# The seam between expert trips: next trip's tokens turned in chunk 11, its first gate/up matmuls placed in chunk 13

### What is the reference?

```python
D_MODEL, N_EXPERTS, TOP_K, D_FF_EXPERT = 1024, 8, 2, 3584
def moe_swiglu(x, g, w_router, w_eg, w_eu, w_ed):
    hf = rms_norm(x, g).reshape(-1, D_MODEL)
    top_v, top_i = lax.top_k((hf @ w_router).astype(jnp.float32), TOP_K)
    gates = jax.nn.softmax(top_v, axis=-1)
    combine = jnp.einsum('tk,tke->te', gates, jax.nn.one_hot(top_i, N_EXPERTS, dtype=jnp.float32))
    y = jnp.zeros_like(hf)
    for e in range(N_EXPERTS):
        he = jax.nn.silu(hf @ w_eg[e]) * (hf @ w_eu[e])
        y = y + combine[:, e:e + 1] * (he @ w_ed[e])
    return x + y.reshape(x.shape)
```

### Which lines change?

The next trip's tokens are gathered (turned) at the end of chunk 11 rather than around the last turn. Both halves of the next trip's gate/up for chunk 0 move into chunk 13, ahead of and behind its turn. ScalarE splits both token halves right behind the silu of chunk 13 and runs the next trip's first silu in that chunk; VectorE does the same with `xe_lo` and the next trip's first `he`. Before the loop these pieces stand once for trip 0.

```diff
             with pe.Fori(0, n_trips) as trip:
...
-                pe.wait_ge(xe_ready, trip * 2 + 1)
-                gate_up(0, 0)
-                pe.wait_ge(xe_ready, trip * 2 + 2)
-                gate_up(0, 1)
                 for ch in range(NCH):
                     if ch + 1 < NCH:
-                        gate_up(ch + 1, 0)
+                        gate_up(trip, ch + 1, 0)
                         turn(ch)
-                        gate_up(ch + 1, 1)
+                        gate_up(trip, ch + 1, 1)
                     else:

+                        with pe.If(trip < n_trips - 1):
+                            pe.wait_ge(xe_ready, trip * 2 + 3)
+                            gate_up(trip, NCH, 0)
+                        turn(ch)
+                        with pe.If(trip < n_trips - 1):
+                            pe.wait_ge(xe_ready, trip * 2 + 4)
+                            gate_up(trip, NCH, 1)
+                    down(ch)
+                    if 1 <= ch <= KT_D:
+                        back(trip, ch - 1)
+                    if ch == SCATTER_AT + 1:
                         with pe.If(trip < n_trips - 1):
                             pe.wait_ge(PT_ready, trip + 2)
                             gather(trip + 1, 0)
-                        turn(ch)
-                        with pe.If(trip < n_trips - 1):
                             gather(trip + 1, 1)
-                    down(ch)
...
             with act.Fori(0, n_trips) as trip:
                 for ch in range(NCH):
-                    act.wait_ge(used, trip * (2 * NCH) + DENSE + 2 * ch + 2)
-                    act.activation(silu_g[:], bank[ch % 2][:, 0:CH], ACT.Silu).then_inc(esilu_ready, 1)
+                    if ch > 0:
+                        silu(trip, ch)
...
                         with act.If(trip < n_trips - 1):
                             xe_split((trip + 1) * 2, 0)
+                            xe_split((trip + 1) * 2, 1)
...
                         with act.If(trip < n_trips - 1):
-                            xe_split((trip + 1) * 2, 1)
                             expert_hi(trip, ch + 2, 0)
+                            silu(trip, NCH)
+                            expert_hi(trip, ch + 2, 1)
                             expert_hi(trip, NCH, 2)
-                            expert_hi(trip, ch + 2, 1)
...
             with dve.Fori(0, n_trips) as trip:
                 for ch in range(NCH):
-                    dve.wait_ge(esilu_ready, trip * NCH + ch + 1)
-                    dve.tensor_tensor(he[:], silu_g[:], bank[ch % 2][:, CH:2 * CH], ALU.mult).then_inc(he_ready, 1)
+                    if ch > 0:
+                        gated(trip, ch)
...
                         with dve.If(trip < n_trips - 1):
                             xe_rest((trip + 1) * 2, 0)
+                            xe_rest((trip + 1) * 2, 1)
                     dve.wait_ge(heT_hi_ready, trip * NCH + ch + 1)
...
                         with dve.If(trip < n_trips - 1):
-                            xe_rest((trip + 1) * 2, 1)
                             expert_lo(trip, ch + 2, 0)
+                            gated(trip, NCH)
+                            expert_lo(trip, ch + 2, 1)
                             expert_down_lo(trip, NCH)
-                            expert_lo(trip, ch + 2, 1)
...
```

More of the change, by code:

```diff
@@ L701, in back, with gate_up @@
                 pe.matmul(out[:, 0:T], oe_lo[:, P * k:P * k + P], PT[:, :], start=False, stop=True).then_inc(y_done, 1)
-            with pe.Fori(0, n_trips) as trip:
[L704 to L713, removed]
+            def gate_up(trip, ch, h):
+                n = DENSE + 2 * ch + h
+                pe.wait_ge(split, trip * (2 * NCH) + n + 1)
+                for k in range(4):
+                    kk = 4 * h + k
+                    last = mm3(bank[ch % 2][:, :], (xe_hi[:, kk * P:kk * P + P], xe_lo[:, kk * P:kk * P + P]),
+                               (w_hi[n % RING][:, 512 * k:512 * k + 512], w_lo[n % RING][:, 512 * k:512 * k + 512]),
+                               kk == 0, kk == KT_D - 1)
+                last.then_inc(used, 1)
+            pe.wait_ge(xe_ready, 1)
+            gate_up(0, 0, 0)
+            pe.wait_ge(xe_ready, 2)
+            gate_up(0, 0, 1)
+            with pe.Fori(0, n_trips) as trip:
                 def turn(ch):
@@ L747, in _ @@
                             gather(trip + 1, 0)
-                        turn(ch)
-                        with pe.If(trip < n_trips - 1):
                             gather(trip + 1, 1)
-                    down(ch)
-                    if 1 <= ch <= KT_D:
-                        back(trip, ch - 1)
                     if ch == TURN_AT:
@@ L1059, in xe_split, with silu @@
                 act.copy(xe_hi[:, 512 * h:512 * h + 512], bank[4 + h][:, :]).then_inc(xe_hi_ready, 1)
+            def silu(trip, ch):
+                act.wait_ge(used, trip * (2 * NCH) + DENSE + 2 * ch + 2)
+                act.activation(silu_g[:], bank[ch % 2][:, 0:CH], ACT.Silu).then_inc(esilu_ready, 1)
             xe_split(0, 0)
             xe_split(0, 1)
+            silu(0, 0)
             with act.Fori(0, n_trips) as trip:
                 for ch in range(NCH):
-                    act.wait_ge(used, trip * (2 * NCH) + DENSE + 2 * ch + 2)
-                    act.activation(silu_g[:], bank[ch % 2][:, 0:CH], ACT.Silu).then_inc(esilu_ready, 1)
+                    if ch > 0:
+                        silu(trip, ch)
                     if ch == SCATTER_AT:
@@ L1499, in expert_down_lo, with gated @@
                                   ALU.subtract).then_inc(d_split, 1)
+            def gated(trip, ch):
+                dve.wait_ge(esilu_ready, trip * NCH + ch + 1)
+                dve.tensor_tensor(he[:], silu_g[:], bank[ch % 2][:, CH:2 * CH], ALU.mult).then_inc(he_ready, 1)
             expert_lo(0, *FIRST_UNITS[3])
@@ L1505, in _ @@
             expert_down_lo(0, 1)
+            gated(0, 0)
             with dve.Fori(0, n_trips) as trip:
                 for ch in range(NCH):
-                    dve.wait_ge(esilu_ready, trip * NCH + ch + 1)
-                    dve.tensor_tensor(he[:], silu_g[:], bank[ch % 2][:, CH:2 * CH], ALU.mult).then_inc(he_ready, 1)
+                    if ch > 0:
+                        gated(trip, ch)
                     if 2 <= ch + 1 < NCH:
```

### What did one profiled run look like?

The page is one execution under the profiler, slowest core; times in us unless marked ns, Lnnn a source line. Parts: engine busy times, 40 slices in busy tenths (PEclk is TensorE's granted clock), DMA queues, the critical chain, the costliest instruction groups (busy, mean ns, idle before and its releaser), DMA issues.

```text
span 1620.1 us, 22323 instructions
## 1 busy us (share of the span) xinstructions
PE 1541.4 (95%) x7942; PEld 1295.8 (80%) x7942; DVE 1244.1 (77%) x1293; ACT 982.9 (61%) x1093; POOL 87.9 (5%) x85
## 2 busy tenths in 40 slices
PE   6997999999978989999999999999999999999998
PEld 5986999999945868878878877877887887887886
DVE  6995545446775468888888888888888888888886
ACT  6564443345453356677676676667667667667674
POOL 1001010012210000000000000000000000000000
PEclk8998999999977979999999999999999999999999
DMA  8930345445360169989988989898998998998992
GB/s 335 178 114 26 130 144 182 157 143 185 129 218 1 53 233 353 355 329 354 356 330 350 357 329 353 346 369 322 339 364 336 342 366 323 348 353 343 343 356 108
DMA packets 64322, 431.39 MB, mean 266 GB/s; under 512 B 7861, under 2 KB 10165, under 8 KB 13712
## 3 DMA queue, kind: packets, MB, share of 16 engines
q1 hardware_dynamic: 57312, 412.38, 67.3%
q0 software_dynamic: 3616, 12.28, 3.2%
q10 hardware_dynamic: 3344, 6.05, 1.1%
HBM read 422.55 MB, written 9.14 MB: 266 GB/s over the span
## 4 chain that ended last, share of the span: by engine, by line
PE 86%; DVE 5%; issue 4%; ACT 3%; DMA 1%; POOL 1%; ACTq 0%; DVEq 0%; POOLq 0%
PE bank L332 25%; PE bank L334 25%; PE bank L333 25%; PE bank L370 3%; PE bank L718 2%; ACT w_hi L1015 1%; DVE w_lo L1401 1%; PE bank L354 1%; PE bank L700 1%; PE bank L701 1%; PE bank L588 1%; DVE oe_lo L1543 0%; DVE d_lo L1498 0%; PE bank L674 0%; PE bank L614 0%
## 5 line engine op out<-in xcount | busy, mean ns | idle before, releaser
L1401 DVE TENSOR_TENSOR w_lo<-land,w_hi 128x2048 fp32r<-128x2048 f32 x224 | 504.0, 2288 | 109.8 <-ACT w_hi L1015 108.8
L1015 ACT CAST w_hi<-land 128x2048 fp32r<-128x2048 f32 x224 | 417.5, 1912 | 3.5 <-issue 3.5
L332 PE MATMUL bank<-w_hi,xe_hi 128*128 128x512 f32 x896 | 365.7, 408 | 0.6 <-DVE xe_lo L1487 0.6
L333 PE MATMUL bank<-w_lo,xe_hi 128*128 128x512 f32 x896 | 355.2, 396 | 0.0
L334 PE MATMUL bank<-w_hi,xe_lo 128*128 128x512 f32 x896 | 354.5, 396 | 0.0
L1018 ACT CAST d_hi<-land 128x2048 fp32r<-128x2048 f32 x112 | 214.2, 1913 | 125.3 <-PE bank L334 125.3
L1498 DVE TENSOR_TENSOR d_lo<-land,d_hi 128x2048 fp32r<-128x2048 f32 x112 | 256.7, 2292 | 24.2 <-ACT d_hi L1018 18.0
L334 PEld LDWEIGHTS bank<-w_hi,xe_lo 128*128 128x128 f32 x896 | 168.8, 188 | 40.9
L332 PEld LDWEIGHTS bank<-w_hi,xe_hi 128*128 128x128 f32 x896 | 168.7, 188 | 34.8 <-issue 1.0
L333 PEld LDWEIGHTS bank<-w_lo,xe_hi 128*128 128x128 f32 x896 | 169.2, 189 | 33.1
L332 PE MATMUL bank<-d_hi,heT_hi 128*128 128x512 f32 x448 | 179.1, 400 | 5.5 <-DVE heT_lo L1520 5.5
(11 more groups left out here) (241 smaller groups left out, 2151.5 us busy)
## 6 DMA issues: line engine op xcount, KB each, us to landing
land<-in_w_expert SPq DMA_DIRECT2D x336, 1024.0 KB, 5.4
land<-in_w_dense SPq DMA_DIRECT2D x54, 1024.0 KB, 4.9
rel_rows<-rb POOLq DMA_DIRECT2D x1, 3072.0 KB, 36.0
bias<-rel_rows ACTq DMA_DIRECT2D x4, 512.0 KB, 4.7
X<-in_x SPq DMA_DIRECT2D x4, 288.0 KB, 5.7
out_y<-X SPq DMA_DIRECT2D x2, 576.0 KB, 2.8
Us<-in_state POOLq DMA_DIRECT2D x1, 1088.0 KB, 9.8
out_conv_s<-Us POOLq DMA_DIRECT2D x1, 1088.0 KB, 8.6
```

The lines of the kernel that those rows point to most:

```text
L332: pe.matmul(out, w[0], x[0], start=start, stop=False)
L333: pe.matmul(out, w[0], x[1], start=False, stop=False)
L1015: act.copy(w_hi[n % RING][:], land[(DENSE + u) % LAND][:]).then_inc(hi_done, 1)
L1401: dve.tensor_tensor(w_lo[n % RING][:], land[slot][:], w_hi[n % RING][:].bitcast(F32), ALU.subtract).then_inc(split, 1)
```

### What were the times without the change?

| what | value |
|---|---|
| time of the profiled execution / its span | 1621.87 us / 1620.1 us |
| granted clock of TensorE, mean | 0.97 |
| busy: PE, DVE, ACT | 1541.4, 1244.1, 982.9 us (95%, 77%, 61%) |
| L1401 `w_lo` (DVE), L1498 `d_lo` (DVE) | 2288, 2292 ns each |
| L1015 `w_hi`, L1018 `d_hi` (ACT) | 1912, 1913 ns each |
| L1078 `heT_hi` (ACT), L1520 `heT_lo` (DVE) | 375, 418 ns each |
| L1096 `oe_hi` (ACT), L1543 `oe_lo` (DVE) | 692, 742 ns each, x14 in the trips with a successor |
| last seam: the first transpose of `gather` on PE starts, behind chunk 12's down product | 1477.51 us |
| 12 matmuls of a gate/up half, started every 0.23 us | 2.8 us |
| PE waits in 583 to 1608 us: L718 for `he` of L1509 | 14.0 us in 12 times, longest 1.3 us |
| PE waits in 583 to 1608 us: L332 for `heT_lo` of L1520 | 5.5 us in 8 times, longest 1.1 us |

### What was predicted before the run?

TensorE bounds the expert trips, stopping only at seams, for VectorE. Reordering without removing VectorE work gives 2.3 + 0.1 + 3.6 = 6.0 us idle per seam against 3.0, +21 us over seven: 1643 us, range 1626 to 1660.

### Faster or slower?

Change in run time: +1.5%.

The kernel became slower: 1644.95 us (median of 4, 1644.33 to 1648.31) against 1621.58 us, a ratio of 1.0147 (95% interval 1.0134 to 1.0161). The profiled execution has a span of 1643.8 us, 23.7 us longer than before, with a mean granted clock of 0.966.

The account below looks back on a forecast made before the run.

Parts of the forecast that it names:

- The first new wait: Ahead of the next trip's gate/up half 0, TensorE free at 1477.5 waits about 2.3 us for `xe_lo`, ready near 1479.8.
- The second new wait: At the next trip's down product, TensorE, done by 1494.5, waits about 3.6 us for the first `heT_lo`, near 1497.6.
- its 1.3 us: At the seam, half 1 ends near 1485.7 and the next silu starts near 1487.0.
- the sum had 8.24: VectorE's list from the second `w_lo` to the first `heT_lo`: 6.04 us as before, plus 2.2 for the `d_lo`.
- the late turn: Last turn follows half 0's 12 matmuls (2.8 us), near 1482.6 where it was 1479.19; VectorE idles meanwhile, awaiting `heT_lo`.
- The sum: Per seam 2.3 + 0.1 + 3.6 = 6.0 us idle against 3.0: +3.0 us, +21 us over seven, 1643 us.
- a fall of the clock behind the gap: A granted clock falling behind the 3.6 us gap at the down product would add time; no size given.
- The other side: VectorE runs far enough ahead that no wait returns: 1621.9 - 21 = 1601 us; faster by over 0.2% has chance 0.16.
- the three old waits: TensorE's seam waits before: 1.08 us last `he`, 0.64 `heT_lo`, 1.28 next trip's first `he`; 3.0 us per seam, 21 in all.

### Why was the prediction right, and where it was off?

**The main cause.** Forecast were 1643 us, measured 1644.95. The change moved TensorE's work ahead of what VectorE could deliver, without making VectorE's list shorter. TensorE waits 2.21 us at each seam for the tokens' remainder, which stands behind the second weight unit of the next trip, and 2.54 us at the trip's first down product, which stands behind five more entries of that list (a weight unit, a down unit, the two halves of `oe_lo` and another down unit); before, the three waits for `he` and `heT_lo` were 3.0 us. The order of the work makes up 10.8 us and the clock that falls at the new gaps 11.8, together 22.6 of the 23.7 us by which the profiled execution is longer. With two units moved on both lists, one behind the tokens and one into the 4.7 us in which VectorE idled, the same matmul order took 1602.45 us, 42.5 us less than the change and 19.2 less than the kernel before.

**The first new wait: right.** Forecast were 2.3 us ahead of the next trip's first gate/up half, for the tokens' remainder `xe_lo`; measured were 2.21. With the second weight unit moved behind the tokens this wait vanished (1627.67 us).

**The second new wait: right in kind, too large.** Forecast were 3.6 us at the first down product, measured 2.54. The term that was too large is the start of "the next silu, which waits for half 1 to end near 1485.7 (starting near 1487.0)", that is 1.3 us from the end of the matmuls to the silu. After the change the silu started at 1506.96, 0.04 us after the half had ended at 1506.92. The prediction names no row for its 1.3 us. In the kernel before, a silu in mid-trip starts 1.28 us behind the first matmul that follows its half 1, as ScalarE is still casting two `w_hi`, and the first silu of a trip stands behind a table load (`ACT_TABLE_LOAD`, in the trace an instruction of its own at the line of the silu) of 1.28 us:

```profile
1463.74 3.72 ACT L1015 CAST w_hi<-land 128x2048 fp32r<-128x2048 f32 x2
1466.08 0.40 PE L332 MATMUL bank<-d_hi,heT_hi 128*128 128x512 f32 x1
1467.36 0.38 ACT L1066 ACTIVATE silu_g<-bank 128x256 f32<-128x256 f32 x1
...
1489.10 1.28 ACT L1066 ACT_TABLE_LOAD   x1
```

Neither holds after the change: ScalarE was idle for 0.69 us ahead of that silu, and of the eight table loads of the kernel before one is left, ahead of the loop. In the kernel before, the load at the last seam held nothing up, as the `he` behind it waited for VectorE, busy with a `d_lo` until 1493.06. From the second `w_lo` to `heT_lo` VectorE's list took 8.26 us, where the sum had 8.24.

**What paces VectorE at the seam: stated too loosely.** The prediction began with the late turn, behind which VectorE idles (4.74 us measured), though its sum went on by the silu that waits for half 1. With the turn alone put back ahead of half 0 that idle time only moved, to 3.49 us ahead of the next `he`, the wait at the first down product stayed at 2.5 us, and the kernel took 1649.13 us. What counts is that the second `w_hi` stands behind the next trip's silu in ScalarE's list, and so behind the whole of half 1. The idle time was still of use: with the first down unit made in it, the wait fell to 0.33 us and the time to 1629.11 us.

The Trainium skill, "TensorE: Matmul & The Clock Gate", section "Architectural detail: the array is 16× 32×32, not 1× 128×128", says that ScalarE's and VectorE's queues are strictly first in, first out. The trace agrees: ScalarE stood idle 7.35 us and VectorE 4.74, each ahead of an entry that waited, and with the same `d_hi` and `d_lo` moved ahead of that entry both ran in this time.

**The sum: right by luck, as two errors cancel.** Forecast were 6.0 us of waits at a seam against 3.0, +21 us in all. (The 21 us of waits that it gave the kernel before are 18.4 us in the trace, as one `he` wait is missing at each of two seams; trips with and without it are within 0.05 us equally long.) Measured were 4.75 against 3.0; the two trips with the clock at 1.0 are 1.54 us longer than before, which makes 10.8 us over seven seams. The prediction named a fall of the clock behind the gap but gave it no price. It fell at five of seven seams once or twice, eight times in all, for some 3.4 us each, with matmuls starting every 0.43 us rather than 0.23, and cost 11.8 us (1.54 us for the first fall at a seam, 1.4 for the second). Without it the kernel would have ended near 1633 us, an estimate worked out from these trips and not run.

The Trainium skill, same page, section "HAM oscillation — how this bites in real kernels", describes matmul groups that start cold after each wait, and prices the loss at half of the time spent at the low clock. On the price the trace comes close: some 3.4 us at 0.5, which is 1.7 us by that price, for a measured loss of 1.4 to 1.54. On the start it differs: behind the first gap of the last seam six matmuls ran at 1.0 before the clock fell, and at two of seven seams it did not fall.

**The other side: reached, but not by this change.** The strongest way to a faster kernel was put at 1601 us, if VectorE ran far enough ahead that none of the three old waits came back. The kernel with both units moved is that case, at 1602.45 us: its trips are 126.02 us long, 2.85 us shorter than before, and only 0.33 us of waits is left at a seam.

### What carries over to other kernels?

Before an engine's work is moved ahead of a wait, read the list of the engine that ends the wait, entry by entry, and reorder that list in the same step: here the identical matmul order was worth +23 us or -19 us, by two units on two lists. When a delay is taken from a trace, look at what the waiting engine was doing: a start that comes late behind a semaphore may only be late because the engine was busy. And price a new TensorE gap with the clock that may follow it, as here the clock cost 11.8 us and the order of the work 10.8.

### What did the runs show of the hardware?

The clock fell at gaps of 2.2 to 2.5 us, shorter than the 3.6 us that the prediction had in mind, and not each time. Gaps of the same length (2.21 us) were followed by 1.2 GHz at five of seven seams of the change, and by an unbroken 2.4 GHz at two; with the first down unit moved, the same 2.21 us gap was followed by 1.2 GHz at all seven. What tells them apart was not tried and stays open.

In the kernel before, a fall of the clock cost next to nothing. It fell at two of seven seams, behind the 1.08 and 0.64 us waits (0.51 in 1223 to 1226 us). Those trips lasted 128.91 us against 128.86 to 128.88: the slow matmuls filled the 1.28 us that TensorE would have waited for the next `he`, and at these two seams that wait is missing.
